# Expert 13's sums merged by GpSimd, expert 14's added by VectorE, tile 0 of the next layer modulated early

## The chip, the core and the metric

One core of a Trainium2 chip runs the whole program. The metric is the device time of one execution, in microseconds. Three runs of the kernel before took 1192.93, 1194.34 and 1195.01 us, median 1194.34.

## What is computed

Two layers of a hybrid backbone over 384 tokens (128 context tokens, 256 latent tokens), width 1024, all in float32:

```
for l in range(2):
    mod = silu(cond) @ w_ada[l] + b_ada[l]              # sh1, sc1, g1, sh2, sc2, g2
    mix, k, v = mixer(rms_norm(x, norm1) * (1 + sc1) + sh1)   # attention and conv branches, gates, w_out
    x = x + g1 * mix
    h = rms_norm(x, norm2) * (1 + sc2) + sh2
    x = x + g2 * moe(h)                                  # 16 experts, top 2 of one group of 4
y = rms_norm(x, final_norm)
```

`moe` is `sum over e of combine[t, e] * (silu(h @ w_gate[e]) * (h @ w_up[e])) @ w_down[e]`. The outputs are y for the 384 tokens, and the context tokens' k and v of each layer.

## The kernel before

The tokens are three tiles of 128 rows (t = 0 is the context, t = 1 and 2 the latent tokens), kept in SBUF as `x_tok` (`x` in the code). Each engine has its own program, written out by hand in the order in which it runs, and the engines meet at semaphores. `full[b]` says that TensorE has filled PSUM bank b, `freed[b]` that it has been read.

**Experts.** The rows that go to an expert are gathered, and all but the widest experts take a form with 64 rows. Experts 0 to 5 write their rows to memory, and they are fetched back later. Experts 6 to 15 are folded back at once: expert e's output rows go back to their tokens by a matmul with a 0/1 matrix (`ownT`, L878 and L879), which leaves six half tiles of 128 x 512 in PSUM (`SUM_BANKS`: bank 0, 1, 4, 7, then 0 and 1 again). VectorE adds each with the token's weight into `nat` (`add_rows`, L1963). This is one expert late: while TensorE does the products of expert e, VectorE adds what expert e - 1 left. In the turn of expert e, VectorE's order is: the low part of the rows of e - 1 (L1947), the 0/1 matrix of expert e (`own_rows`, L1925, three instructions), the sums of tiles 0 and 1 of e - 1 (four instructions), the hidden product of expert e (`hidden`, L1939), the sums of tile 2 (two instructions). TensorE's order is gate (L820), back of tiles 0 and 1 of e - 1, up (L820), two groups of transposes (L831 for the 0/1 matrix, L838 for `hid`), back of tile 2, down (L853). The transposes of `hid` wait for VectorE's L1939.

**The end of a layer.** Once VectorE has taken expert 14's sums of a tile, GpSimd multiplies `nat` by the gate rows `g2b` (L1848) and adds the product to x (L1850), a tile at a time. Expert 15's sums do not go through `nat`: VectorE multiplies each half tile from PSUM by weight and gate into `routed` (L1915), then adds `routed` to x (L1919). ScalarE squares each half tile that is ready (`square_half`, L1369) and takes the root for its tile (L1377), VectorE inverts it and scales a unit matrix by it (`root_out`, L1893 and L1896), TensorE turns and scales x with that matrix (`turn_x`, L802), and ScalarE and VectorE modulate one half of the result each into `hT` (`modulate`, L1387 and L1905). In the kernel before, VectorE adds all expert 15's tiles, with tile 0's root between tile 1's last and tile 2's first half, and both engines start modulating only when all squares and roots are through. The next layer's first product (`qkv_product`, L907) needs tile 0 modulated and comes behind TensorE's turning of tiles 0 and 1.

**The end of the kernel.** There x is normed instead: GpSimd multiplies tiles 0 and 1 by the final norm (L1854), ScalarE multiplies them by 1/rms (L1731), and VectorE does both at once for tile 2 (L2437, two halves). ScalarE issues the four stores.

## Time and profile before

| | |
|---|---|
| runs | 1192.93, 1194.34, 1195.01 us |
| profiled execution | 1193.36 us, its span 1191.6 us |
| TensorE busy | 1096.3 us, 92% of the span |
| VectorE busy | 639.9 us, 54% |
| ScalarE busy | 454.3 us, 38% |
| GpSimd busy | 70.9 us, 6% |
| granted TensorE clock, mean | 0.978 |
| DMA | 319.94 MB, 268 GB/s over the span |

The page gives busy time, the span in 40 slices, the DMA queues, the chain of waits that ended last, and the costliest groups of instructions. PE is TensorE, DVE VectorE, ACT ScalarE, POOL GpSimd. Layer 0's experts end at about 600 us, layer 1's at about 1171 us, so that the change is to be looked for in two stretches of some 40 us each.

### The profile page before, as it was taken

To read this page: it belongs to the slowest core of one execution; us is meant where nothing else is said; L and a number is where in the kernel's file an instruction comes from. 1 tells how busy PE (TensorE), PEld (TensorE's weight loads), DVE (VectorE), ACT (ScalarE), POOL (GpSimd) and SP (SyncE) were. 2 spreads that over 40 slices of the span, in tenths; PEclk is the share of its full clock that TensorE was granted. 3 is DMA by queue.
4 is the path that set the end of the run, shared out by engine and by line. 5 is a ranking of instruction groups with operands and counts; after the bars stand their busy time and mean duration, and the time that the engine had idled before them with its cause. 6 is when DMAs were issued, how large, how long until landed. Compare 5 with 4: busy or idle time off the path is not lost.

```text
span 1191.6 us, 18071 instructions
## 1 busy us (share of the span) xinstructions
PE 1096.3 (92%) x6379; PEld 756.0 (63%) x6380; DVE 639.9 (54%) x1270; ACT 454.3 (38%) x815; POOL 70.9 (6%) x84
## 2 busy tenths in 40 slices
PE   3999889999998999899989988999999999999993
PEld 1799667768873444555469967775987554445551
DVE  0466899876550002554464779997647000245456
ACT  2434666454431122122254265765333221112224
POOL 2000000000100000100230000000001000000006
PEclk9999999999998999899999998999999999999996
DMA  7833655633598999999943364554117999999971
GB/s 305 293 111 126 246 211 203 219 109 109 206 409 340 391 382 418 416 420 421 389 151 107 124 224 170 212 213 177 38 60 295 355 410 424 419 418 419 422 326 54
DMA packets 84821, 319.94 MB, mean 268 GB/s; under 512 B 9409, under 2 KB 41569, under 8 KB 53452
## 3 DMA queue, kind: packets, MB, share of 16 engines
q1 hardware_dynamic: 77104, 302.25, 65.4%
q10 hardware_dynamic: 4428, 9.30, 2.1%
q0 software_dynamic: 3200, 7.26, 1.6%
q8 instruction: 49, 0.80, 0.3%
q14 instruction: 40, 0.33, 0.1%
HBM read 316.54 MB, written 8.95 MB: 273 GB/s over the span
## 4 chain that ended last, share of the span: by engine, by line
PE 59%; DVE 22%; DMA 10%; issue 6%; ACT 2%; DVEq 1%; POOL 0%; SPq 0%; POOLq 0%; ACTq 0%
PE ps L820 10%; PE ps L853 9%; DVE conv L2088 7%; PE ps L823 6%; PE ps L907 5%; PE ps L959 3%; PE ps L960 3%; PE ps L961 3%; PE ps L1173 3%; DMA back_rows<-expert_rows,row_at 3%; DMA ring<-in_w_in 2%; DMA ring<-in_w_e_up 2%; DMA ring<-in_w_ada 2%; DVE w_lo L2104 2%; PE ps L1081 2%
## 5 line engine op out<-in xcount | busy, mean ns | idle before, releaser
L1939 DVE TENSOR_TENSOR hid<-silu,ps 128x256 f32<-128x256 f32 (+1 forms) x32 | 14.8, 463 | 229.7 <-PE ps L820 117.9
L2088 DVE SCALAR_TENSOR_TENSOR conv<-ub,dw,conv 128x414 f32<-128x414 f32 x240 | 137.1, 644 | 0.1
L961 PE MATMUL ps<-h_hi,w_lo 128*128 128x384 f32 x384 | 130.1, 339 | 0.0
L820 PE MATMUL ps<-second,xgT 128*64 128x256 f32 x896 | 106.5, 386 | 4.1 <-issue 4.0
L820 PEld LDWEIGHTS ps<-second,xgT 128*64 128x64 f32 x896 | 65.8, 138 | 45.8 <-issue 20.8
L959 PE MATMUL ps<-h_hi,gate_hi 128*128 128x384 f32 x256 | 90.4, 353 | 0.3 <-DVE w_lo L2104 0.3
L1963 DVE SCALAR_TENSOR_TENSOR nat<-ps,weight,nat 128x512 f32<-128x512 f32 x96 | 66.2, 745 | 41.8 <-PE ps L879 41.8
L960 PE MATMUL ps<-h_lower,gate_hi 128*128 128x384 f32 x256 | 86.9, 339 | 0.0
L961 PEld LDWEIGHTS ps<-h_hi,w_lo 128*128 128x128 f32 x384 | 73.0, 190 | 0.0
L1405 ACT ACTIVATE hidT<-ps 128x256 f32<-128x256 f32 (+1 forms) x32 | 13.4, 417 | 153.4 <-PE ps L838 153.4
L853 PE MATMUL ps<-ring,hidT 128*64 128x512 f32 (+1 forms) x256 | 70.3, 610 | 1.2 <-issue 0.5
L820 PE MATMUL ps<-ring,xgT 128*64 128x256 f32 x576 | 66.3, 381 | 1.5 <-DMA ring<-in_w_e_gate 1.2
L853 PE MATMUL ps<-second,hidT 128*64 128x512 f32 (+1 forms) x256 | 65.2, 596 | 1.2 <-issue 1.1
L907 PE MATMUL ps<-ring,hT 128*128 128x256 f32 x288 | 62.9, 379 | 0.1
L780 PE MATMUL ps<-ring,condT 128*32 128x512 f32 x384 | 49.9, 634 | 12.4 <-DMA ring<-in_w_ada 12.4
L1947 DVE TENSOR_TENSOR orow_lo<-ps,orow_hi 64x512 fp32r<-64x512 f32 (+1 forms) x40 | 27.6, 689 | 60.2 <-ACT orow_hi L1425 55.1
L820 PEld LDWEIGHTS ps<-ring,xgT 128*64 128x64 f32 x576 | 43.3, 137 | 26.1 <-issue 8.6
L907 PEld LDWEIGHTS ps<-ring,hT 128*128 128x128 f32 x288 | 54.4, 190 | 7.8 <-issue 0.5
L959 PEld LDWEIGHTS ps<-h_hi,gate_hi 128*128 128x128 f32 x256 | 49.2, 192 | 6.1 <-issue 3.6
L853 PEld LDWEIGHTS ps<-ring,hidT 128*64 128x64 f32 (+1 forms) x256 | 24.8, 150 | 39.4 <-issue 37.9
L960 PEld LDWEIGHTS ps<-h_lower,gate_hi 128*128 128x128 f32 x256 | 49.3, 193 | 0.0
L1425 ACT ACTIVATE orow_hi<-ps 64x512 fp32r<-64x512 f32 (+1 forms) x40 | 23.7, 592 | 59.8 <-PE ps L853 59.3
(292 smaller groups left out, 2050.9 us busy)
## 6 DMA issues: line engine op xcount, KB each, us to landing
ring<-in_w_ada SPq DMA_DIRECT2D x48, 1024.0 KB, 7.9
second<-in_w_e_gate SPq DMA_DIRECT2D x32, 1024.0 KB, 11.4
second<-in_w_e_up SPq DMA_DIRECT2D x32, 1024.0 KB, 12.5
ring<-in_w_e_gate SPq DMA_DIRECT2D x32, 1024.0 KB, 15.6
second<-in_w_e_down SPq DMA_DIRECT2D x32, 1024.0 KB, 15.9
ring<-in_w_e_up SPq DMA_DIRECT2D x32, 1024.0 KB, 16.0
ring<-in_w_e_down SPq DMA_DIRECT2D x32, 1024.0 KB, 13.6
ring<-in_w_in SPq DMA_DIRECT2D x30, 1024.0 KB, 9.6
```

The costliest lines, as they stand in the source:

```text
L780: last = pe.matmul(ps[32 * j:32 * j + 32, b, :], condT[:, k, :], rows[:, j * 512:(j + 1) * 512], start=(k == 0), stop=(k == KD - 1))
L820: last = pe.matmul(ps[64 * hh:64 * hh + 64, b, 0:256], rows[:, k, 0:64], slots[at][:, o:o + 256], start=(k == 0), stop=(k == KD - 1))
L823: last = pe.matmul(ps[:, b, :], rows[:, k, :], slots[at][:, kk * 512:(kk + 1) * 512], start=(k == 0), stop=(k == KD - 1))
L853: last = pe.matmul(out, cols, slots[4 + part][:, o:o + 512], start=(k == 0), stop=(k == KE - 1))
L907: last = pe.matmul(ps[:, b, 0:256], hT[:, k, t * P:(t + 1) * P], ring[slot_of(l, "qkv", c, 0)][:, k * 256:(k + 1) * 256], start=(k == 0), ...
L959: pe.matmul(ps[:, b, 0:T], upper, hi[:, k, 0:T], start=(k == 0), stop=False)
L960: pe.matmul(ps[:, b, 0:T], upper, lower_rhs(k), start=False, stop=False)
L961: last = pe.matmul(ps[:, b, 0:T], lower[:, o:o + P], hi[:, k, 0:T], start=False, stop=(k == k_tiles - 1))
L1173: last = pe.matmul(ps[:, b, 0:HALF], part[:, t, k * P:(k + 1) * P], place[:, t, half_at * HALF:(half_at + 1) * HALF], start=(i == 0), stop ...
L1947: dve.tensor_tensor(orow_lo[a:z, o:o + 512], ps[a:z, 5 + h, :], orow_hi[a:z, o:o + 512].bitcast(F32), ALU.subtract).then_inc(fr[5 + h], 1)
L1963: dve.scalar_tensor_tensor(sums, ps[:, b, :], weight[:, t, bass.ds(at, 1)], sums, ALU.mult, ALU.add).then_inc(fr[b], 1)
L2088: dve.scalar_tensor_tensor(conv[:, i, :], src, w, conv[:, i, :], ALU.mult, ALU.add).then_inc(tapped, 1)
```

## The change

1. GpSimd's merge of `nat` into x (L1848, L1850) waits for the sums up to expert 13 (`NE - 3`) instead of 14.
2. Expert 14's sums no longer go into `nat`. In expert 15's turn, at the same places in its order, VectorE adds them to x as it does expert 15's: two instructions per half tile (L1915, L1919) instead of one (`add_late`), after GpSimd's merge of that tile.
3. Expert 15's six half tiles come in the order (0,0), (0,1), (1,0), root of tile 0, (1,1), (2,0), root of tile 1. In layer 0 VectorE then modulates tile 0 of the next layer, adds (2,1), and modulates tile 1. ScalarE modulates tile 0 after the fourth of its six squares and tile 1 after the last.
4. At the end of the kernel VectorE alone norms all three tiles (`y_rows`, two halves each of 128 x 512): tile 0 after (2,1), tile 2 and then tile 1 after the last root. GpSimd's L1854 and ScalarE's L1731 are gone. ScalarE issues five stores instead of four.
5. `hT` and `nat`, and what shares their memory, change places in layer 1, so that layer 1's `hT` doesn't lie on layer 0's gate rows and `routed`. The next layer's first stage uses the banks 2, 3, 4, 7, 0, 1 instead of 7, 4, 0, 1, 7, 4.

The diff, cut to its core (renamings of the form `hT` to `home[l].hT` are left out):

```diff
-        layers.append(take(PRE_USES + (NEXT_USES if l + 1 < DEPTH else [])))
+        stages = PRE_USES if l == 0 else [("n1", [2, 3, 4, 7, 0, 1])] + PRE_USES[1:]
+        layers.append(take(stages + (NEXT_USES if l + 1 < DEPTH else [])))
...
+        for l in range(DEPTH):
+            h = Homes()
+            one, other = ("hT_home", "nat_home")[::1 if l % 2 == 0 else -1]
+            h.hT = over(f"hT{l}", one, 0, [P, KD, T], F32)
+            h.nat = over(f"nat{l}", other, 0, [P, NT, D], F32)
...
+            h.g2b = over(f"g2b{l}", one, 0, [P, 2, D], F32)
+            h.routed = over(f"routed{l}", one, 2 * D, [P, 2, 512], F32)
...
@@ scalar @@
-                for t in range(NT):
+                for t in range(NT) if l == 0 else (NT - 1,):
                     modulate("n1", 0, t, l)
...
                 for i in range(2 * NT):
                     act.wait_ge(x_r, l * (4 * NT) + (2 * NT + i + 1))
                     square_half(2 * l + 2, BY_TILE, i)
-                    if l == DEPTH - 1 and i == 3:
-                        y_tile(0)
-            y_tile(1)
-            for h in range(2):
-                act.wait_ge(y_r, h + 1)
-                act.dma_start(A["y_sample"][0, P:2 * P, h * 512:(h + 1) * 512], x[:, NT - 1, h * 512:(h + 1) * 512]).then_inc(y_out, 16)
+                    if l + 1 < DEPTH and i == 3:
+                        act.wait_ge(mod_r, l * 2 + 3)
+                        modulate("n1", 0, 0, l + 1)
+                if l + 1 < DEPTH:
+                    modulate("n1", 0, 1, l + 1)
+            act.wait_ge(y_r, 2)
+            act.dma_start(A["y_prompt"][0], x[:, 0, :]).then_inc(y_out, 16)
+            for i, t in enumerate((2, 1)):
+                for h in range(2):
+                    act.wait_ge(y_r, 2 * i + (h + 3))
+                    act.dma_start(A["y_sample"][0, (t - 1) * P:t * P, h * 512:(h + 1) * 512], x[:, t, h * 512:(h + 1) * 512]
+                                  ).then_inc(y_out, 16)
@@ gpsimd @@
                     for b, u in SUM_BANKS[2 * t:2 * t + 2]:
-                        pool.wait_ge(freed[b], expert_use(b, l, NE - 2) + (u + 1))
+                        pool.wait_ge(freed[b], expert_use(b, l, NE - 3) + (u + 1))
...
-            for t in range(NT - 1):
-                pool.wait_ge(rms_r, 2 * DEPTH * NT + (t + 1))
-                pool.tensor_tensor(x[:, t, :], x[:, t, :], fnormb[:], ALU.mult).then_inc(y_scaled, 1)
@@ vector @@
+            def add_late(tiles):
+                for t in tiles:
+                    dve.wait_ge(x_merged, l * (2 * NT) + 2 * t + 2)
+                    add_routed(full, freed, lambda b: expert_use(b, l, NE - 2), NE - 2, x_late, [(t, 0), (t, 1)])
+            def add_last(halves, signal):
+                for t, h in halves:
+                    dve.wait_ge(x_late, l * (2 * NT) + (2 * t + h + 1))
+                    add_routed(full, freed, lambda b: expert_use(b, l, NE - 1), NE - 1, signal, [(t, h)])
...
-                        add_rows(full, freed, lambda b: expert_use(b, l, before_e), before_e, range(0, 2), before_e == GATHERED)
+                        if e == NE - 1:
+                            add_late(range(0, 2))
+                        else:
+                            add_rows(full, freed, lambda b: expert_use(b, l, before_e), before_e, range(0, 2), before_e == GATHERED)
                         hidden(full, freed, lambda b: expert_use(b, l, e), expert_use(4, l, e) - 1, small)
-                        add_rows(full, freed, lambda b: expert_use(b, l, before_e), before_e, range(2, NT), before_e == GATHERED)
+                        if e == NE - 1:
+                            add_late(range(2, NT))
+                        else:
+                            add_rows(full, freed, lambda b: expert_use(b, l, before_e), before_e, range(2, NT), before_e == GATHERED)
...
                 def no_further():
...
-                    last_rows(x_r)
+                    last_lo()
+                    add_last([(0, 0), (0, 1), (1, 0)], x_r)
                     root_out(2 * l + 2, 0)
-                    last_tile(x_r)
+                    add_last([(1, 1), (2, 0)], x_r)
+                    root_out(2 * l + 2, 1)
+                    if l + 1 < DEPTH:
+                        modulate("n1", 0, 0, l + 1)
+                        add_last([(2, 1)], x_r)
+                        modulate("n1", 0, 1, l + 1)
+                    else:
+                        add_last([(2, 1)], x_r)
+                        y_rows(0)
...
                 usual_or_over(dve, ahead, no_further, further)
-                for t in range(1, NT):
-                    root_out(2 * l + 2, t)
+                root_out(2 * l + 2, NT - 1)
+                if l + 1 == DEPTH:
+                    y_rows(2)
+                    y_rows(1)
```

## Rows read from the trace of the kernel before

**Rows 1.** Timeline of VectorE, layer 1's experts 14 and 15: start us, us, engine, line, names, [idle before].
```profile
1145.62 2.73 DVE L1963 SCALAR_TENSOR_TENSOR nat<-ps,weight,nat 128x512 f32<-128x512 f32 x4 [1.51 <-PE ps L879]
...
1157.19 0.68 DVE L1925 TENSOR_SCALAR own<-count,rank_at 128x128 f32<-128x128 f32 x3
1159.39 2.72 DVE L1963 SCALAR_TENSOR_TENSOR nat<-ps,weight,nat 128x512 f32<-128x512 f32 x4 [1.52 <-PE ps L879]
1163.43 0.42 DVE L1939 TENSOR_TENSOR hid<-silu,ps 128x256 f32<-128x256 f32 x1 [1.32 <-issue]
```

**Rows 2.** Timeline of VectorE, layer 0's experts 14 and 15.
```profile
572.20 2.73 DVE L1963 SCALAR_TENSOR_TENSOR nat<-ps,weight,nat 128x512 f32<-128x512 f32 x4 [1.48 <-PE ps L879]
...
588.01 2.73 DVE L1963 SCALAR_TENSOR_TENSOR nat<-ps,weight,nat 128x512 f32<-128x512 f32 x4 [3.41 <-PE ps L879]
592.37 0.42 DVE L1939 TENSOR_TENSOR hid<-silu,ps 128x256 f32<-128x256 f32 x1 [1.62 <-issue]
```

**Rows 3.** Timeline of GpSimd, both layers' merges: the first of each, the last of layer 1.
```profile
589.60 2.36 POOL L1848 TENSOR_TENSOR nat<-nat,g2b 128x1024 f32<-128x1024 f32 x1 [88.48 <-DVE nat L1963]
...
1160.97 2.37 POOL L1848 TENSOR_TENSOR nat<-nat,g2b 128x1024 f32<-128x1024 f32 x1 [86.24 <-DVE nat L1963]
...
1172.93 2.68 POOL L1850 TENSOR_TENSOR x_tok<-x_tok,nat 128x1024 f32<-128x1024 f32 x1
```

**Rows 4.** Timeline of VectorE, expert 15's sums and what follows in layer 0.
```profile
600.65 0.75 DVE L1915 SCALAR_TENSOR_TENSOR routed<-ps,weight,g2b 128x512 f32<-128x512 f32 x1 [1.06 <-PE ps L879]
...
602.11 0.74 DVE L1915 SCALAR_TENSOR_TENSOR routed<-ps,weight,g2b 128x512 f32<-128x512 f32 x1
602.89 2.07 DVE L1919 SCALAR_TENSOR_TENSOR x_tok<-routed,ones,x_tok 128x512 f32<-128x512 f32 x1
...
607.97 0.28 DVE L1896 TENSOR_SCALAR diag<-ident,rstd 128x128 f32<-128x128 f32 x1
...
612.67 1.36 DVE L1905 TENSOR_SCALAR hT<-ps,coef,mod 128x128 f32<-128x128 f32 x4
```

**Rows 5.** Timeline of ScalarE there: one root, the modulation.
```profile
605.75 0.29 ACT L1377 ACTIVATE rms<-ssq,half_ms 128x1 f32<-128x1 f32 x1
...
612.26 2.90 ACT L1387 ACTIVATE hT<-ps,mod,coef 128x128 f32<-128x128 f32 x8
```

**Rows 6.** Timeline of TensorE there: turning of tiles 0, 1, first product.
```profile
608.40 3.03 PE L802 MATMUL ps<-diag,x_tok 128*128 128x128 f32 x16 [2.74 <-DVE diag L1896]
611.69 2.46 PE L802 MATMUL ps<-diag,x_tok 128*128 128x128 f32 x16 [0.26 <-DVE diag L1896]
614.28 3.69 PE L907 MATMUL ps<-ring,hT 128*128 128x256 f32 x16
```

**Rows 7.** Timeline of VectorE, the end of the kernel.
```profile
1171.72 0.75 DVE L1915 SCALAR_TENSOR_TENSOR routed<-ps,weight,g2b 128x512 f32<-128x512 f32 x1 [1.07 <-PE ps L879]
...
1186.27 1.41 DVE L2437 SCALAR_TENSOR_TENSOR x_tok<-x_tok,rstd,fnormb 128x512 f32<-128x512 f32 x2
```

**Rows 8.** Timeline of ScalarE's queue: the last stores.
```profile
1187.21 0.35 ACTq L1734 DMA_DIRECT2D out_y_sample<-x_tok  x1
1187.60 1.28 ACTq L1746 DMA_DIRECT2D out_y_sample<-x_tok  x2
```

**Rows 9.** DMA of window 1170 to 1192: GB/s in 40 slices of 0.55 us.
```profile
GB/s 0 0 0 0 0 0 0 0 0 0 0 0 30 0 0 0 0 0 0 0 0 0 0 0 290 402 261 0 0 0 15 0 82 395 410 365 380 276 0 0
```

**Rows 10.** Windows of 2 us: PE busy and PEclk (granted clock) matter here.
```profile
598.00:600.00 2.00, 0.15 (x2) 0.18 (x4) 1.38 (x2) 1.96 (x3) 2.00 (x2) 1.00 1.06 353
600.00:602.00 2.00, 2.00 (x12) 1.00 (x11) 1.31 (x2) 0.27 (x2) 1.92 (x2) 1.00 1.09 360
...
608.00:610.00 2.00, 1.60 (x11) 1.63 (x12) 1.97 (x4) 1.18 (x4) 0.00 (x0) 0.80 0.60 193
610.00:612.00 2.00, 1.74 (x8) 1.48 (x8) 1.47 (x4) 1.53 (x6) 0.00 (x0) 0.50 0.08 27
612.00:614.00 2.00, 2.00 (x16) 1.96 (x15) 1.70 (x6) 1.97 (x7) 0.00 (x0) 0.85 0.02 9
```

More of the change, by code:

```diff
@@ L191, in build @@
         x = sb("x_tok", [P, NT, D])
[L192 to L193 removed]
+        sb("hT_home", [P, KD, T])
+        sb("nat_home", [P, NT, D])
         qkv = sb("qkv", [P, NT, 768])
@@ L274, in build @@
         xgT = over("xgT", "probs", 0, [P, KD, P], F32)
-        xgT_odd = over("xgT_odd", "nat", 0, [P, KD, P], F32)
-        out_rows = [over(f"out_rows{b}", "nat", (1 + b) * D, [P, D], F32) for b in range(2)]
-        back_rows = [over("back_rows0", "qkv", 0, [P, D], F32), over("back_rows1", "hT", 2 * D, [P, D], F32)]
         count768 = late_over("count768", [P, ROWS])[:]
@@ L1384, in modulate @@
                 c = min(t, 1)
-                dst = hT if which == 0 else h2T
+                dst = home[l].hT if which == 0 else h2T
                 for k in range(4):
@@ L1902, in modulate @@
                 c = min(t, 1)
-                dst = hT if which == 0 else h2T
+                dst = home[l].hT if which == 0 else h2T
                 for k in range(4):
@@ L1958, in add_rows @@
                         dve.wait_ge(fs[b], n_of(b) + (u + 1))
-                        sums = nat[:, t, 512 * h:512 * h + 512]
+                        sums = home[l].nat[:, t, 512 * h:512 * h + 512]
                         if anew:
@@ L2011, in _ @@
                     coefficients(0, 0)
-                for t in range(NT):
+                for t in range(NT) if l == 0 else (NT - 1,):
                     modulate("n1", 0, t, l)
```

143 lines of the change are left out of this document (68 added, 75 removed).

## The prediction

> **What bounds the kernel now.** The page comes first: TensorE is busy for 92% of the span, but the change touches no matmul, so the question is what TensorE waits for in two short stretches. The chain of waits and the timelines of the engines give them. In each layer's turn of expert 15 the chain runs through TensorE's products, VectorE's hidden product (start 592.37 in layer 0, 1163.43 in layer 1, [rows 1, 2]), the transposes, the down product and VectorE's low rows, to the first of expert 15's sums, at 600.65 and 1171.72 [rows 4, 7]. I call that instant S. From the hidden product to S it is 8.28 and 8.29 us. After S the chain is VectorE's sums, then in layer 0 squares, root, turning and modulation up to TensorE's first product at 614.28 (S + 13.63) [rows 6], and in layer 1 the last norm and the stores, up to the span's end at 1191.6 (S + 19.88). So any delay of the hidden product of expert 15 counts in full, and so does what is saved after S. Both are changed, in opposite directions and in both layers.
>
> **Expert 14's sums cost two instructions a half tile.** One sum into `nat` comes every 0.66 us (four in 2.73 us, of which the last takes 0.75) [rows 2]. A half tile by L1915 and L1919 takes 602.11 - 600.65 = 1.46 us, 0.78 to the second instruction and 0.68 to the next half tile [rows 4]. Four of them stand ahead of the hidden product.
> Layer 0: from 588.01, four times 1.46 end the queue at 593.85. The hidden product started at 592.37, so it is late by 1.5 us, provided that GpSimd is through. GpSimd now starts one expert earlier: 589.60 - (588.01 - 572.20) = 573.79 [rows 2, 3]. Its instructions follow at (1172.93 - 1160.97)/5 = 2.39 us [rows 3], so the six end at 573.79 + 5 x 2.39 + 2.36 = 588.1. The first addition to x is at 588.79: just free of it.
> Layer 1: the turns are shorter. GpSimd starts at 1160.97 - (1159.39 - 1145.62) = 1147.20, its fifth instruction runs from 1156.8 to 1159.1, its sixth from 1159.15 to 1161.5. Here it meets VectorE. What that does is seen in L1919, whose operands all lie in SBUF: it takes 0.75 us alone, but 2.07 where it started at 602.89 beside a merge [rows 4], so it waits until GpSimd's instruction is nearly over (about 0.2 us before its end) and then runs. Instructions that read PSUM don't wait: the hidden product takes its 0.42 us at 1163.43 in the middle of a merge [rows 1, 3]. So the first addition of expert 14, at 1159.39 + 0.78 = 1160.17, waits until about 1161.3, 1.1 us. No row shows the three instructions of the next 0/1 matrix (L1925, 0.68 us, at 1157.19) beside a merge [rows 1]. At least they don't wait: then the queue ends at 1159.39 + 5.84 + 1.1 = 1166.3, and the hidden product is late by 2.9. In the middle they wait once, for the fifth instruction, until 1158.9, which pushes the first sum to 1159.5 and the sixth merge to 1159.45, so that its lock ends at 1161.6 and the hidden product comes at 1159.5 + 5.84 + 1.3 = 1166.65, late by 3.2. At most the sixth merge slips in behind the first of the three, the other two wait for it, and the sums start at 1161.8: late by 4.2. I take 3.2, since L1925 also has its operands in SBUF, like the row at 602.89, and since its three instructions overlap each other (0.68 us for three).
> The Trainium skill, "SBUF — State Buffer", in its rules on the shared port pair, states that a VectorE instruction with two SBUF inputs, or a copy or tensor_scalar in a two-port mode, is fully blocked by a GpSimd instruction that reads SBUF, whichever started first keeping the pair to its end. The trace agrees with it for L1919 (2.07 against 0.75 us). By that rule L1925 would be blocked too, which is the middle case, and the rule speaks against this change, which moves the merges over VectorE's queue in expert 15's turn. Without it the term would be 2.9.
> The sums of tile 2 stand behind the hidden product and cost nothing: two half tiles are 2.9 us, from some 1.6 us after it, and the low rows are due 5.8 us after it. If that cover were gone, they would cost 1.5 us.
>
> **TensorE's clock.** In layer 1 TensorE ends up at 1163.3 and then waits for the hidden product for some 3.3 us, with one short group of transposes in it. An idle stretch of 2.74 us ahead of 608.40 [rows 6] was followed by windows with a granted clock of 0.80, 0.50 and 0.85 [rows 10]; with 0.50 the level of 1.2 GHz, that is (0.20 + 0.50 + 0.15) x 2 / 0.5 = 3.4 us at 1.2 GHz, in which at most 1.7 us of work at 2.4 GHz is lost. A window with 0.15 us of work in 2 us [rows 10] was followed by clock 1.00, so it isn't certain. After the longer wait in layer 1 I expect the fall, and its stretch to lie partly over the wait: 1.3 us, bounds 0 and 1.7. In layer 0 the wait is only 1.5 us longer and broken by the same transposes: 0.
>
> **After S in layer 0.** The addition stalled at 602.89 loses its 1.3 us, since no merge is left. Tile 0's root stands behind three half tiles, at S + 4.38; its root is ready, since a root is through 1.08 us after its tile's last addition (602.89 + 2.07 = 604.96 to 606.04) [rows 4, 5], which is S + 4.1. Its matrix starts at S + 4.6, TensorE's turning 0.43 us later (607.97 to 608.40), at S + 5.0 instead of S + 7.75. Tile 1's root is at S + 4.78 + 2 x 1.46 = S + 7.70, its turning at S + 8.33. It takes 2.46 us as in [rows 6], at a lowered clock, and ends at S + 10.8. Meanwhile VectorE modulates tile 0 from S + 8.1 for 1.36 us, and ScalarE from S + 7.4 for half of 2.90 us [rows 4, 5]: both are through by S + 9.5, before TensorE is free. The first product starts at S + 10.9 instead of S + 13.63, a gain of 2.7. At full clock both turnings are shorter by some 0.5 us: 3.2. I take 2.9. The same 2.9 us pass to tile 2, whose turning stands behind the product, and to the rest of the layer, where TensorE runs without a gap. The loads hang on TensorE's use of the ring and move with it.
>
> **After S in layer 1.** Nothing of GpSimd is left there, so three stalls of the kind at 602.89 [rows 4], 1.3 us each, are gone. VectorE: three half tiles, root, two half tiles, root (S + 7.5), (2,1) at S + 7.67, tile 0's norm S + 9.1 to 10.5, the last root at S + 10.45 (ready, since (2,1) is added by S + 9.2 and 1.08 us follow). Then tile 2 and tile 1, four halves at 0.66 from S + 10.8, where before two began at 1186.27 = S + 14.55 [rows 7]. The last is through at S + 13.5, and its store is issued there, where before the last was issued at about 1188.24 = S + 16.5 [rows 8]: a gain of 3.0 if the time from issue to end stays 3.4 us. But the stores before were held by bandwidth: 1 MB from 1187.9 to 1190.7 at 365 to 410 GB/s [rows 9], though issued from 1187.21 on. Now tile 0's 0.5 MB flows from S + 11.35, the rest (issued 0.65 us apart) behind it, and 1.57 MB at 390 GB/s end at S + 15.4; with the 0.9 us that came behind the last byte before, S + 16.3. Gain 3.6, bounds 3.0 and 4.0 (stores that keep up with their issue). The fourth and fifth halves on VectorE cost nothing more than this, and ScalarE's and GpSimd's share is gone.
>
> **The sum.** Layer 0: + 1.5 - 2.9 = -1.4. Layer 1: + 3.2 + 1.3 - 3.6 = +0.9. Together -0.5 us. The change of memory places and banks costs 0: the same banks are freed in time by sums and hidden products long past. Against the profiled execution of 1193.36 (span 1191.6 and 1.76 around it) that is 1192.9; the median of the runs is 0.98 higher, and 1194.34 - 0.5 gives 1193.8.
>
> **Rivals.** (a) The clock holds in expert 15's turn: without the 1.3, -1.8, 1192.5. For it: the window at 598. Against it: the wait of 3.3 us is longer than any gap shown. (b) Everything at its good bound: L1925 doesn't wait, the turnings run at full clock, the stores keep up: 1.5 - 3.2 + 2.9 - 4.0 = -2.8, 1191.5. (c) GpSimd's sixth merge slips in between VectorE's: 4.2 for 3.2 and some 0.3 in layer 0, +1.3 on the sum: 1195.1. (d) The early modulation doesn't do what it says: something else (tile 1's turning at half clock, a weight chunk) holds the first product where it was, and only the stall of 1.3 us is gained in layer 0: +1.6 on the sum, 1195.4. (e) Slower: TensorE's clock falls behind each gap that the change lengthens or moves, in expert 15's turn of both layers and again between the turnings and the first product of layer 1, each costing up to 1.7 us: -1.8 + 5.1 = +3.3, 1197.6. It decides from the second full stretch on. For it: 3.4 us of lowered clock in [rows 10] at just this place; against it: in layer 0 TensorE's gaps after S get shorter, not longer.
>
> **How the numbers follow.** Forecast 0.40; (a) 0.25; (b) 0.10; (c) 0.08; (d) 0.07; (e) 0.10. About 0.2% (2.4 us) is what a measurement of this kernel can tell from no change. Faster by more than that: (b) and the good half of (a)'s spread, 0.20. Slower: (e) and the bad ends of (c) and (d), 0.14. Within: 0.66. The range leaves out most of (e) above and the end of (b) below: 1190.9 to 1196.8.
>
> **What would show it.** The two instructions per half tile at expert 15's place, with the hidden product 1.5 and 3.2 us later against the end of up; a long L1925 or L1919 in layer 1 only; a granted clock under 1 around its down product; six sums without a stall after S; the first product of layer 1 at S + 10.9; the end at S + 16.3. It would be wrong if waiting VectorE instructions delayed more than their own length, or if a gap on TensorE in layer 0 fell at the slow clock.

## The result, and the profile after

| | before | after |
|---|---|---|
| runs of this comparison | 1192.93 us median (1192.4 to 1195.01, five runs) | 1198.42 us median (1195.59 to 1201.1, five runs) |
| profiled execution | 1193.36, span 1191.6 | 1195.59, span 1193.9 |
| granted TensorE clock, mean | 0.978 | 0.981 |

The ratio is 1.0041 with a 95% interval of 1.0025 to 1.0058: slower by 0.4%, some 5 us. The forecast was 1193.8, its range ended at 1196.8. The profiled execution is the fastest of the five after; its span is 2.3 us longer than that of before. A second profile of the same kernel, below, is 3.7 us longer still.

The page of the kernel after shows the same TensorE work (before: 1096.3 us) and 13 us more of VectorE (before: 639.9):

```profile
span 1193.9 us, 18090 instructions
PE 1095.7 (92%) x6379; PEld 755.6 (63%) x6380; DVE 652.7 (55%) x1286; ACT 452.0 (38%) x813; POOL 65.1 (5%) x82
```

In the code after, the 0/1 matrix is L1941, the two instructions of a half tile L1919 and L1923, the hidden product L1955, the low rows L1963, sums into `nat` L1979, the returned rows L2389, back L890 and L891, down L865, the turning L814, the first product L919, the last norm L2421. Other kernels below differ from these by a few lines.

VectorE's timeline, layer 1, experts 14 and 15 (start, us, engine, line):

```profile
1142.72 1.41 DVE L1963 TENSOR_TENSOR orow_lo<-ps,orow_hi 64x512 fp32r<-64x512 f32 x2 [5.55 <-issue]
...
1155.35 1.41 DVE L1963 TENSOR_TENSOR orow_lo<-ps,orow_hi 64x512 fp32r<-64x512 f32 x2 [3.00 <-ACT orow_hi L1437]
1156.80 4.37 DVE L1941 TENSOR_SCALAR own<-count,rank_at 128x128 f32<-128x128 f32 x3
1161.19 0.75 DVE L1919 SCALAR_TENSOR_TENSOR routed<-ps,weight,g2b 128x512 f32<-128x512 f32 x1
...
1166.99 0.41 DVE L1955 TENSOR_TENSOR hid<-silu,ps 128x256 f32<-128x256 f32 x1
1168.87 0.75 DVE L1919 SCALAR_TENSOR_TENSOR routed<-ps,weight,g2b 128x512 f32<-128x512 f32 x1 [1.47 <-PE ps L891]
...
1171.11 0.75 DVE L1923 SCALAR_TENSOR_TENSOR x_tok<-routed,ones,x_tok 128x512 f32<-128x512 f32 x1
1174.43 1.41 DVE L1963 TENSOR_TENSOR orow_lo<-ps,orow_hi 64x512 fp32r<-64x512 f32 x2 [2.57 <-ACT orow_hi L1437]
1176.90 0.75 DVE L1919 SCALAR_TENSOR_TENSOR routed<-ps,weight,g2b 128x512 f32<-128x512 f32 x1 [1.06 <-PE ps L891]
```

GpSimd's timeline beside it, the first and the last two of its six merge instructions (called the first to the sixth merge below):

```profile
1146.70 2.37 POOL L1857 TENSOR_TENSOR nat<-nat,g2b 128x1024 f32<-128x1024 f32 x1 [73.79 <-DVE nat L1979]
...
1156.21 2.36 POOL L1857 TENSOR_TENSOR nat<-nat,g2b 128x1024 f32<-128x1024 f32 x1
1158.65 2.43 POOL L1859 TENSOR_TENSOR x_tok<-x_tok,nat 128x1024 f32<-128x1024 f32 x1
```

The three instructions of the 0/1 matrix, 0.68 us before [rows 1], take 4.37: they wait for the fifth merge, and the sixth starts at 1158.65 between them and holds the others until 1161.1. The Trainium skill, "SBUF — State Buffer", SBUF: two separate sides, states that VectorE and GpSimd share a pair of SBUF ports, which is held for one instruction at a time while the other engine blocks. The trace agrees, and it shows that the port pair changes hands between two instructions of a group. The same three instructions take 4.21 us in layer 0 (585.39 to 587.8 is the sixth merge there).

VectorE's timeline, layer 0, expert 15 and the turning:

```profile
583.70 4.21 DVE L1941 TENSOR_SCALAR own<-count,rank_at 128x128 f32<-128x128 f32 x3
587.94 0.75 DVE L1919 SCALAR_TENSOR_TENSOR routed<-ps,weight,g2b 128x512 f32<-128x512 f32 x1
...
593.75 0.41 DVE L1955 TENSOR_TENSOR hid<-silu,ps 128x256 f32<-128x256 f32 x1
...
601.17 1.41 DVE L1963 TENSOR_TENSOR orow_lo<-ps,orow_hi 64x512 fp32r<-64x512 f32 x2 [2.41 <-ACT orow_hi L1437]
603.65 0.75 DVE L1919 SCALAR_TENSOR_TENSOR routed<-ps,weight,g2b 128x512 f32<-128x512 f32 x1 [1.07 <-PE ps L891]
...
608.19 0.29 DVE L1901 TENSOR_SCALAR diag<-ident,rstd 128x128 f32<-128x128 f32 x1
```

TensorE's timeline in the two layers, and windows of 2 us with the granted clock (PEclk, the third figure from the end; 1.00 is 2.4 GHz, 0.50 is 1.2 GHz):

```profile
595.61 4.90 PE L865 MATMUL ps<-ring,hidT 128*64 128x512 f32 x16
...
608.63 2.02 PE L814 MATMUL ps<-diag,x_tok 128*128 128x128 f32 x16
611.92 2.02 PE L814 MATMUL ps<-diag,x_tok 128*128 128x128 f32 x16 [1.27 <-DVE diag L1901]
613.78 3.62 PE L919 MATMUL ps<-ring,hT 128*128 128x256 f32 x16
...
1166.44 0.52 PE L843 MATMUL ps<-ident,own 128*128 128x128 f32 x3 [3.52 <-DVE routed L1919]
...
1168.70 5.08 PE L865 MATMUL ps<-ring,hidT 128*64 128x512 f32 x16
```

```profile
594.00:596.00 2.00, 1.79 (x8) 0.88 (x10) 0.38 (x2) 1.31 (x3) 0.00 (x0) 0.69 0.84 243
596.00:598.00 2.00, 2.00 (x6) 0.47 (x4) 1.94 (x3) 0.40 (x2) 0.00 (x0) 0.50 0.97 300
...
1168.00:1170.00 2.00, 2.00 (x8) 0.66 (x10) 1.09 (x2) 1.64 (x3) 0.00 (x0) 0.55 0.04 8
1170.00:1172.00 2.00, 2.00 (x8) 0.57 (x6) 1.83 (x3) 0.00 (x0) 0.00 (x0) 0.60 0.00 0
```

The clock fell in the down product of both layers (4.90 and 5.08 us instead of the 3.65 of before). And the end, VectorE's last norm and the stores' queue:

```profile
1187.52 2.74 DVE L2421 SCALAR_TENSOR_TENSOR x_tok<-x_tok,rstd,fnormb 128x512 f32<-128x512 f32 x4
```

```profile
1187.44 0.37 ACTq L1750 DMA_DIRECT2D out_y_prompt<-x_tok  x1
1188.30 2.45 ACTq L1754 DMA_DIRECT2D out_y_sample<-x_tok  x4
```

**The two traces against each other.** TensorE runs the same 6379 matmuls in the same order in both, so each matmul's start can be subtracted from its fellow's. After minus before, us, with S as in the prediction (603.65 and 1176.90 after; 600.65 and 1171.72 before):

| stretch | after - before | forecast |
|---|---|---|
| up to layer 0's expert 15 | -0.2 | 0 |
| layer 0: hidden product (593.75 - 592.37, plus 0.2) | +1.6 | +1.5 |
| layer 0: hidden product to S (9.90 - 8.28) | +1.6 | 0 |
| layer 0: S to the first product (10.13 - 13.63) | -3.5 | -2.9 |
| in between, up to 1140 | -1.2 | 0 |
| layer 1, expert 14's turn, at 1142 | +1.4 | 0 |
| layer 1: hidden product (1166.99 - 1163.43, plus 0.4) | +4.0 | +3.2 |
| layer 1: hidden product to S (9.91 - 8.29) | +1.6 | +1.3 |
| layer 1: S to the end (17.0 - 19.88) | -2.9 | -3.6 |
| sum | +2.4 | -0.5 |

Without the two rows of luck (-0.2 and -1.2) the terms add up to +3.8. The second profile of the same kernel, below, gives +4.9 by the same reckoning, with 1.2 us more between hidden product and S in layer 1. The medians are 5.5 us apart here, and 4.2 in the second comparison of the two kernels below.

The -1.2 is mostly luck of one execution, 1.0 of it between 950 and 970: before has a granted clock of 0.69 and 0.50 in the windows from 960 to 964, after has 1.00 there. The +1.4 has no counterpart in the prediction. The low rows of expert 13, the first row of VectorE's fence above, stand behind 5.55 us of idle time that nothing in the profile ends, and start some 2.6 us late. What VectorE does just then is in the DMA queues. Of 1138 to 1146 us the view lists for the kernel after, beside the weights' queue,

```profile
q14 instruction: 2, 0.02, 0.5%
```

and for the kernel before no such line: two fetches of VectorE's own instructions, 8 KB each, at 1139.32 and 1144.34. In the straight code of layer 1, from 690 to 780 us, such fetches follow each other after 124 to 130 recorded instructions in the traces of this case, so that 8 KB are 128 instructions. The next VectorE instruction of any kind, the register load that begins the turn, is at 1141.24, 1.92 us after the first fetch.

### The profile page after: what moved, and what is told of

The parts are those of the page before. It is cut to its first block, busy times and chain, and to the rows that moved or that the text cites. A ratio compares the mean times of both kernels' runs of the same rounds, so it can differ in the third digit from the quotient of the medians.

```text
span 1193.9 us, 18090 instructions
## 1 busy us (share of the span) xinstructions
PE 1095.7 (92%) x6379; PEld 755.6 (63%) x6380; DVE 652.7 (55%) x1286; ACT 452.0 (38%) x813; POOL 65.1 (5%) x82
## 4 chain that ended last, share of the span: by engine, by line
PE 59%; DVE 24%; issue 6%; DMA 6%; ACT 2%; DVEq 1%; SPq 0%; POOL 0%; POOLq 0%; ACTq 0%
PE ps L832 10%; PE ps L865 9%; DVE conv L2104 7%; PE ps L835 6%; PE ps L919 5%; PE ps L971 3%; PE ps L972 3%; PE ps L973 3%; PE ps L1185 3%; DMA back_rows<-expert_rows,row_at 3%; DMA ring<-in_w_in 2%; DVE w_lo L2120 2%; PE ps L1091 2%; PE ps L1092 2%; PE ps L1093 2%
## 5 line engine op out<-in xcount | busy, mean ns | idle before, releaser
L1955 DVE TENSOR_TENSOR hid<-silu,ps 128x256 f32<-128x256 f32 (+1 forms) x32 | 14.8, 463 | 223.9 <-PE ps L832 116.7
L1979 DVE SCALAR_TENSOR_TENSOR nat<-ps,weight,nat 128x512 f32<-128x512 f32 x84 | 57.9, 744 | 33.3 <-PE ps L891 33.3
L865 PE MATMUL ps<-ring,hidT 128*64 128x512 f32 (+1 forms) x256 | 71.4, 619 | 1.1 <-issue 0.3
L865 PE MATMUL ps<-second,hidT 128*64 128x512 f32 (+1 forms) x256 | 65.2, 596 | 1.1 <-issue 0.9
L919 PE MATMUL ps<-ring,hT 128*128 128x256 f32 x288 | 62.8, 379 | 0.0
L1963 DVE TENSOR_TENSOR orow_lo<-ps,orow_hi 64x512 fp32r<-64x512 f32 (+1 forms) x40 | 27.6, 689 | 61.9 <-ACT orow_hi L1437 49.7
L919 PEld LDWEIGHTS ps<-ring,hT 128*128 128x128 f32 x288 | 54.4, 190 | 7.5 <-issue 0.2
L865 PEld LDWEIGHTS ps<-ring,hidT 128*64 128x64 f32 (+1 forms) x256 | 24.7, 152 | 40.9 <-issue 39.4
```

Of the source, the lines that this page charges most:

```text
L865: last = pe.matmul(out, cols, slots[4 + part][:, o:o + 512], start=(k == 0), stop=(k == KE - 1))
L919: last = pe.matmul(ps[:, b, 0:256], home[l].hT[:, k, t * P:(t + 1) * P], ring[slot_of(l, "qkv", c, 0)][:, k * 256:(k + 1) * 256], start=(k ...
L1963: dve.tensor_tensor(orow_lo[a:z, o:o + 512], ps[a:z, 5 + h, :], orow_hi[a:z, o:o + 512].bitcast(F32), ALU.subtract).then_inc(fr[5 + h], 1)
L1979: dve.scalar_tensor_tensor(sums, ps[:, b, :], weight[:, t, bass.ds(at, 1)], sums, ALU.mult, ALU.add).then_inc(fr[b], 1)
```

## The experiments

Four questions were open: does the loss sit in expert 15's turn alone; how much of it is TensorE's clock; what are the late VectorE instructions elsewhere; and what does the merge that slips in cost. In all runs below the kernel before ran beside it, and ratios are to it.

### Each half of the change alone, the clock, and the kernel again

The changed end alone (parts 3, 4 and 5 of the change), from the kernel after:

```diff
-                        pool.wait_ge(freed[b], expert_use(b, l, NE - 3) + (u + 1))
+                        pool.wait_ge(freed[b], expert_use(b, l, NE - 2) + (u + 1))
...
-                        if e == NE - 1:
-                            add_late(range(0, 2))
-                        else:
-                            add_rows(full, freed, ...)
+                        add_rows(full, freed, ...)
```

> The changed kernel without parts 1 and 2: expert 14's sums go into nat again and GpSimd merges behind them; the new order behind S, the early modulation, the last norm on VectorE, and the exchanged memory stay. My theory: the loss sits in expert 15's turn alone, and the part behind S is a gain. In the changed kernel it was 3.5 us in layer 0 and 2.9 in layer 1; here the last merge again stalls one addition in each layer (1.3 us), so 2.2 + 1.6 = 3.8 us less than before, ratio 0.997, and the hidden product of expert 15 where it was before. Rival: the early modulation, the other banks or the exchanged memory cost something elsewhere (the changed kernel's runs lie up to 5 us above its profiled one): then this one is at 1.000 or above, and its runs spread like those of the changed kernel.

Measured: 1197.71 us median (12 runs), ratio 1.0023 [1.0012, 1.0035]. The gain was there and went away again: TensorE was 3.3 us ahead of the kernel before until 1080 us, 3.1 behind at 1100. The rows are VectorE's and TensorE's at expert 10:

```profile
1083.99 2.60 DVE L2390 SCALAR_TENSOR_TENSOR nat<-back_rows,row_w,nat 128x1024 f32<-128x1024 f32 x2 [4.20 <-issue]
```

```profile
1089.66 0.90 PE L890 MATMUL ps<-orow_hi,ownT 64*128 64x512 f32 x2 [4.04 <-DVE orow_lo L1964]
...
1091.77 5.79 PE L832 MATMUL ps<-second,xgT 128*64 128x256 f32 x32
```

VectorE takes the returned rows 4.20 us after its last instruction (0.8 in the kernel before, behind the rows' landing), TensorE waits 4.04 us instead of 0.63, and its clock falls behind the wait: the next products take 5.79 us instead of 3.67. Two fetches stand beside it, at 1082.0 and 1087.0, and VectorE's next instruction comes 1.94 us after the first of them. So the theory that the whole loss is in expert 15's turn fell.

The changed sums alone (parts 1 and 2), from the kernel after: `root_out`, `modulate`, the last norm, memory and banks as before, and

```diff
-                    add_last([(0, 0), (0, 1), (1, 0)], x_r)
-                    root_out(2 * l + 2, 0)
-                    add_last([(1, 1), (2, 0)], x_r)
-                    ...
+                    add_last([(0, 0), (0, 1), (1, 0), (1, 1)], x_r)
+                    root_out(2 * l + 2, 0)
+                    add_last([(2, 0), (2, 1)], x_r)
```

> The kernel before with parts 1 and 2 alone: merge from expert 13 on, expert 14's sums added in two instructions per half tile. My theory: S comes 3.2 us later in layer 0 and 5.6 in layer 1, as in the changed kernel (hidden product 1.6 and 4.0 us later, the rest is TensorE at half clock in the down product), and one stall of 1.3 us behind S is gone in each layer: +6.2 us, ratio 1.0052. Rival: if the loss is in the part behind S or in the memory, this is at +3.2 or less. In the trace: three instructions of the 0/1 matrix over 4 us, a granted clock near 0.5 to 0.7 in the down product of both layers.

Measured: 1204.09 us median (6 runs), ratio 1.0076 [1.0059, 1.0094], 9 us, where 6.2 were expected. From the low rows of expert 14 to S layer 1 took 24.2 us (1161.13 to 1185.33) instead of the 15.97 of before; the 0/1 matrix took 4.49. Of the rest of the loss 1.7 us are low rows that came late beside two fetches, at 1103.8 and 1108.8. Two more fetches stand at 1178.6 and 1181.0, beside the low rows of expert 15, which start 1.99 us after the down product's end instead of 0.65, some 1.3 us late. So the sums do what was expected, and about 3 of the 9 us come from where VectorE's code lies, not from them.

TensorE kept busy while it waits for expert 15's hidden product, by multiplications into a bank that is free then and read by nobody:

```diff
                         up(small)
+                        if over is not None:
+                            pe.wait_ge(freed[2], expert_use(2, l, NE - 1) + 1)
+                            stay_busy(2, 4 if l + 1 < DEPTH else 14)
                         turn_own()
```

> The changed kernel, with dummy products (512 columns, bfloat16, into bank 2 after ScalarE has read it) between expert 15's up product and the transposes: 4 in layer 0, 14 in layer 1, which fill TensorE's wait for VectorE. If the clock fell because of that wait, the down products are back from 4.90 and 5.08 us to 3.65, and the kernel is 2.6 to 3.2 us under the changed one of this batch; the hidden product stays where it is. Rival: the clock falls for another reason (time of the execution, the gaps before), then the down products stay near 5 us and the time with them, or a dummy queued too long delays the transposes (at most 0.5 us).

and, on the same chip, the changed kernel again, as it is:

> The changed kernel once more, for a second trace and for the other three on the same chip. Its five runs lay from 1195.59 to 1201.10 and the one with a trace was the lowest. Theory: about 1.004 again, and a trace of some 1198 shows further falls of the clock, 1.7 us each, at places that vary with the run; by the rival (work that is really longer, such as other stalls of VectorE) the trace shows longer stretches at full clock.

Measured: 1199.19 (8 runs), ratio 1.0037 [1.0025, 1.005], and 1198.6 (7 runs), 1.0039 [1.0024, 1.0055]. No difference that the intervals would show, where 2.6 to 3.2 us were expected. The dummies did what they were for, since the down product took 3.65 us in both layers, but the low rows did not follow it. Layer 1 of the busy kernel, VectorE's hidden product and low rows, and TensorE's down product:

```profile
1171.09 0.41 DVE L1958 TENSOR_TENSOR hid<-silu,ps 128x256 f32<-128x256 f32 x1
...
1178.03 1.41 DVE L1966 TENSOR_TENSOR orow_lo<-ps,orow_hi 64x512 fp32r<-64x512 f32 x2 [2.29 <-ACT orow_hi L1440]
```

```profile
1172.59 3.65 PE L865 MATMUL ps<-ring,hidT 128*64 128x512 f32 x16
```

From hidden product to low rows it is 6.94 us (6.95 in layer 0), 5.81 before in both layers, with the same down product; the low rows of the kernel before in layer 1:

```profile
1169.24 1.41 DVE L1947 TENSOR_TENSOR orow_lo<-ps,orow_hi 64x512 fp32r<-64x512 f32 x2 [2.79 <-ACT orow_hi L1425]
```

ScalarE's rows were there (it started on them at 1176.27, and before the low rows followed such a start by 0.62 us). What is in the way is VectorE itself: its last addition of tile 2 ends 2.29 us ahead of the low rows, and no trace here has less than 2.28 at this place. The slower clock costs only what exceeds this: hidden product to S takes 9.42 busy and 9.90 after. In the second profile of the changed kernel, where the clock was at 0.50 for longer,

```profile
1172.00:1174.00 2.00, 2.00 (x6) 0.50 (x6) 1.97 (x3) 0.42 (x2) 0.00 (x0) 0.50 0.00 0
1174.00:1176.00 2.00, 2.00 (x6) 0.47 (x4) 0.86 (x2) 0.00 (x0) 0.00 (x0) 0.50 0.01 4
```

the down product took 5.76 and the same stretch 11.13. That is 1.2 of the 3.7 us between the two profiles of one kernel; 1.9 more are between 950 and 980, where the first had its luck. In layer 0 of this second profile the clock held: the down product took 3.65 and the low rows still came 6.96 us behind the hidden product. So the fall of the clock in layer 0 belongs to one execution and the 1.14 us of VectorE's queue to both.

To test VectorE's queue, the four instructions of tile 2 went behind the low rows, in the busy kernel:

```diff
-                        if e == NE - 1:
-                            add_late(range(2, NT))
-                        else:
+                        if e < NE - 1:
                             add_rows(full, freed, ...)
...
                     by_narrow(dve, last_narrow, lambda small: rows_lo(...))
+                    add_late(range(2, NT))
```

> The changed kernel with TensorE kept busy in expert 15's wait, and with the first sums of tile 2 (expert 14's, four VectorE instructions) moved from behind the hidden product to behind the low rows of expert 15. With TensorE kept busy the clock held, but the low rows still came 6.94 and 6.95 us behind the hidden product, 5.81 before the change. Theory 'VectorE's queue': the four instructions (2.98 us, from 1.67 us behind the hidden product) and the 2.3 us that VectorE needs from the last of them to the low rows set it: with them out of the way the low rows start 5.8 us behind the hidden product in both layers. Rival 'the low rows wait for something of TensorE or ScalarE': still 6.9 us. The first sum of expert 15 then stands behind the four instructions, some 5.3 us after the low rows' start instead of 2.48, so that the kernel is some 3 us slower as a whole; the start of the low rows alone is what it is run for.

Measured, one run: span 1199.1. VectorE's rows in layer 1:

```profile
1172.05 0.41 DVE L1958 TENSOR_TENSOR hid<-silu,ps 128x256 f32<-128x256 f32 x1
1177.86 1.41 DVE L1966 TENSOR_TENSOR orow_lo<-ps,orow_hi 64x512 fp32r<-64x512 f32 x2 [5.39 <-ACT orow_hi L1440]
```

5.81 us, and 5.81 in layer 0 (595.54 to 601.35): the stretch is back to what it was before. So 1.14 of the 1.6 us between hidden product and S are VectorE's queue, in each layer, and about 0.5 the clock, in the first profile. The clock's price in layer 1 differs from one execution to the next: 0.5 and 1.7 us in the two profiles of the changed kernel, 2.4 in the run of the next section (11.86 for the stretch).

### The merge that slips in

```diff
                     pool.wait_ge(x_merged, l * (2 * NT) + (2 * t + 1))
+                    if t == NT - 1:
+                        pool.wait_ge(own_r, l * BACK + (NE - 1 - (GATHERED - 2)))
                     pool.tensor_tensor(x[:, t, :], x[:, t, :], home[l].nat[:, t, :], ALU.add)
```

> The changed kernel, where GpSimd's sixth merge of a layer waits until VectorE's three instructions for expert 15's 0/1 matrix are through, so that it can't start between them. Theory 'the sixth merge slips in' (rival c of the prediction): these three take 2.3 us or less in layer 1 instead of 4.37 and 0.7 in layer 0 instead of 4.21; the first sum behind them is then held by the sixth merge in place of it, so that expert 15's hidden product in layer 1 is 0.5 to 1.0 us earlier, late by 3.2 instead of 4.0. Rival 'VectorE is blocked for the whole of GpSimd's work, in whatever order': the hidden product comes no earlier.

Measured, one run (1199.06). VectorE, layer 1:

```profile
1158.95 2.23 DVE L1943 TENSOR_SCALAR own<-count,rank_at 128x128 f32<-128x128 f32 x3
1161.21 0.75 DVE L1921 SCALAR_TENSOR_TENSOR routed<-ps,weight,g2b 128x512 f32<-128x512 f32 x1
1162.00 2.24 DVE L1925 SCALAR_TENSOR_TENSOR x_tok<-routed,ones,x_tok 128x512 f32<-128x512 f32 x1
```

The matrix takes 2.23 us instead of 4.37, the wait for the sixth merge moves to the first addition (2.24 instead of 0.75), as the prediction's middle case had it. From the low rows of expert 14 to the hidden product it is 11.00 us (1157.51 to 1168.51) instead of 11.64. In layer 0 the matrix took 2.10, not the 0.7 expected, since it still waits for the fifth merge. The merge that slips in costs 0.64 us in layer 1.

### Where VectorE's code lies

The two fetches close together, called the pair from here on, stood at another place in each of the three versions, and at the same instruction in both profiles of the changed kernel. The versions differ in one thing that no instruction shows: how many VectorE instructions stand ahead of layer 1's experts. If that decides, the kernel before must be made slower by instructions that are never executed. They went into the branch for overfull experts, which this input does not take:

```diff
                 def further():
+                    if l == 0:
+                        for _ in range(16):
+                            dve.memset(full_f[:], 0.0)
                     last_rows(x_over)
```

> The kernel before with 16 VectorE instructions added in a branch that is never taken: no executed instruction changes, but VectorE's code of layer 1 lies 16 instructions further on, as in the kernel with the changed end alone. Theory 'place of the code': around layer 1's expert 10 (1080 to 1090 us) two instruction fetches of VectorE's queue come 5 us apart, the additions of returned rows start some 2 us late behind them, TensorE waits some 4 us there, and the time is 3 to 6 us above the kernel before: ratio 1.003 to 1.005. Rival 'an earlier arrival collides with the returned rows' (nothing arrives earlier here), or 'something in the changed end itself': no such pair of fetches, 1.000.

Measured: 1198.38 (11 runs), ratio 1.003 [1.0014, 1.0047]. Slower, with no executed instruction changed. But the pair stood at 1099.1 and 1104.1, a turn later than expected, where the low rows came late:

```profile
1102.52 1.41 DVE L1947 TENSOR_TENSOR orow_lo<-ps,orow_hi 64x512 fp32r<-64x512 f32 x2 [5.81 <-issue]
```

The same for the other two kernels, with 112 instructions in the changed end alone, and 84 in the changed kernel:

> The kernel with the changed end alone (early modulation, last norm by VectorE) with 112 never executed VectorE instructions added, so that the code of layer 1 lies again as in the kernel before, counted modulo the 128 instructions of one fetch. Theory 'place of the code': no pair of fetches 5 us apart between 1070 and 1150 us, no wait of 4 us at expert 10, and the gains of the changed end (1.4 us in layer 0, 1.5 us or more at the end, and about 1 us in between) are kept: ratio 0.997, some 3.8 us below the kernel before. Rival 'the changed end itself costs it': ratio 1.002 as without the added instructions.

> The changed kernel with 84 never executed VectorE instructions added: its VectorE code of layer 1 lies modulo 128 as that of the kernel before. Theory 'place of the code': the late low rows of expert 13 (5.55 us before them, 2.6 too many) are gone, 1.4 us or more below the changed kernel, ratio 1.002 to 1.003; what is left of the loss is expert 15's turn with its sums (3.2 and 5.6 us late) against the gains behind them (3.5 and 2.9). Rival 'only expert 15's turn counts': ratio 1.004, as the changed kernel.

Measured: 1197.57 (11 runs), ratio 1.0016 [1.0004, 1.0028], and 1203.09 (5 runs), 1.0064 [1.0047, 1.0082]. Both misses: not 0.997 and not better than the changed kernel, but worse than it. Both had the pair at expert 10, as the changed end alone. In the straight code of layer 1, where a fetch comes every 128 instructions, both had their fetches 13 or 14 recorded instructions earlier than the kernel before, the padded kernel before 37 to 41. All three fit, the last one roughly, if the padding counts for its own number and 16 more. That rule was made from these three runs; the next three test it:

> The kernel with the changed end alone, with 96 never executed VectorE instructions instead of 112. In the run with 112 the fetches of layer 1's straight code stood 13 recorded VectorE instructions earlier than in the kernel before, as in the kernel without any padding; in the padded kernel before (16) they stood 37 to 41 earlier, where 16 was meant. All fit if the added branch counts for some 16 instructions more than are written in it. Theory 'place of the code', corrected by this: with 96 the fetches stand as in the kernel before, no two come 5 us apart between 1020 and 1150 us, TensorE has no wait of 4 us at expert 10, and the time is 3 to 4 us below the kernel before: ratio 0.997. Rival 'the changed end has its own cost at expert 10': the pair stands at 1082 and 1087 us again, 1.002.

> The changed kernel with 68 never executed VectorE instructions, which by the same count puts its fetches of layer 1 where the kernel before has them. Theory 'place of the code': no low rows or additions of returned rows held before 1160 us, 1.4 us or more below the changed kernel: ratio 1.001 to 1.003; what is left of the loss is expert 15's turn. Rival: as the changed kernel, 1.004, or as with 84 instructions, 1.006.

> Control: the kernel before with 112 never executed VectorE instructions in the same place, which by the corrected count is 128, one whole fetch. Theory 'place of the code': fetches where the kernel before has them, ratio 1.000. Rival 'any padding costs time, whatever its length': 1.003, as with 16.

Measured: 1190.9 (9 runs), ratio 0.9966 [0.9952, 0.998]; 1197.89 (9 runs), 1.003 [1.0016, 1.0045]; 1196.06 (12 runs), 1.0007 [0.9996, 1.0018], all three as expected. In none of the three is there a pair between 1020 and 1160, and the returned rows come on time again. VectorE in the changed end with 96:

```profile
1082.62 2.60 DVE L2390 SCALAR_TENSOR_TENSOR nat<-back_rows,row_w,nat 128x1024 f32<-128x1024 f32 x2 [0.93 <-DMA back_rows<-expert_rows,row_at]
```

Ten kernels by this, the fetches in layer 1's experts from the trace's list of transfers, the cost there from TensorE's starts against the kernel before:

```
kernel                    shift   pair of fetches    late                   cost us
before                      0     none               -                      -
before + 112              128     none               -                      -
changed end + 96          128     none               -                      -
changed kernel + 68       128     none               -                      -
changed end                16     1082.0, 1087.0     returned rows, e. 10   6.4
changed end + 112         144     1083.9, 1088.9     returned rows, e. 10   5.9
changed kernel + 84       144     1086.8, 1091.8     returned rows, e. 10   6.5
changed sums               28     1103.8, 1108.8     low rows               1.7
before + 16                32     1099.1, 1104.1     low rows               1.7
changed kernel             44     1139.3, 1144.3     low rows, expert 13    1.4
```

Shift is the number of VectorE's instructions ahead of layer 1's experts, less that of the kernel before. Equal shifts modulo 128 give equal places. The run with tile 2's sums behind the low rows moved the code too, to a shift of 34, and its pair stands at 1102.9 and 1107.9, at the same instruction as with 28 and 32; its low rows came late in the same way. In all seven kernels with a pair in layer 1's experts VectorE's next instruction comes 1.92 to 1.96 us after the first fetch of the pair. The kernel before + 16 has, like the changed sums, two more fetches close together (1166.8 and 1169.2) beside the low rows of expert 15, and lost another 2.4 us there: the low rows are 1.2 us late, and the cause of the rest stays open.

The same stall stands in layer 0 of every kernel here, the one before included. There the pair is at 477.1 and 482.1, and VectorE takes expert 10's returned rows as late as the changed end alone does in layer 1:

```profile
479.21 2.61 DVE L2373 SCALAR_TENSOR_TENSOR nat<-back_rows,row_w,nat 128x1024 f32<-128x1024 f32 x2 [4.24 <-issue]
```

The padding lies behind layer 0's experts and can't move it: in all 14 traces the idle time at this place is 4.19 to 4.45 us. What it costs in layer 0, and whether padding ahead of it would win that back, was not tried.

The Trainium skill, "Runtime: NRT & Kernel Launch", Instruction fetch mechanics, states that instructions are fetched ahead in sequence, and that a taken branch to a target outside the fetched blocks stalls until its block is there. The trace agrees with the mechanism: all these late instructions are in expert turns, where VectorE's code branches over the variants for narrow and wide experts that are not taken, and in each of them VectorE's next instruction comes 1.8 to 2.0 us after the start of a fetch. The page gives blocks of 16 KiB, that is 256 instructions; on VectorE's queue the packets are of 8 KB, 128 instructions apart in straight code, and a shift of 128 gives the place of no shift, so here the measurement decides for 128.

## Why the prediction was wrong

**Three steps of the sum failed; the largest is "The sums of tile 2 stand behind the hidden product and cost nothing".** That term was put at 0 and measured 1.14 us in each of the two layers, since VectorE's queue, and not TensorE's down product, then decides when the low rows start. Next comes a term that the sum does not have: outside expert 15's turn and what follows it, everything was put at 0, and 1.4 us were lost in expert 14's turn to a fetch of VectorE's instructions. The third is "In the middle they wait once", 0.8 us too little. The forecast of the two gains behind S was nearly right. Term by term:

- **Layer 0, hidden product + 1.5**: measured 1.6. Right, but with luck: the term asks only whether the first addition clears GpSimd's last instruction, and leaves out that the three instructions of the matrix, at 583.70, stand beside two merges (rival (c) alone put some 0.3 us on that). They took 4.21 us and ended as the first sum was due (587.94 against 588.01 before).
- **Layer 1, hidden product + 3.2**: measured 4.0. Rival (c) is what happened, the sixth merge in between VectorE's three, forecast at 4.2. With it held back 3.3 was measured (3.96 - 0.64), where 3.2 was forecast. (c) had a chance of 0.08, and its condition, whether a group of overlapping instructions keeps the port pair, was in no row.
- **"The sums of tile 2 stand behind the hidden product and cost nothing"**: failed, 1.14 us in each layer. The two half tiles take 2.98 us from 1.67 us behind the hidden product, which I had; what I left out are the 2.3 us that VectorE spends between two turns without a busy instruction. In the kernel before the same step lies within a gap of 2.79 us, in which VectorE waits for ScalarE anyway. 1.67 + 2.98 + 2.29 = 6.94 against 5.81 due.
- **The clock, 1.3 in layer 1 and 0 in layer 0**: in the first profile it fell in both, but costs about 0.5 in each, since VectorE's queue was next. In layer 0 the fall was not expected; in the second profile it did not come before the low rows. In layer 1 it came in both, and cost 1.7 in the second (11.13 - 9.42), the prediction's upper bound. Rival (e) named three falls at 1.7; two of them came in the first profile, at another price, and its time (1197.6) is near the measured one for other reasons than it gave.
- **After S in layer 0, -2.9**: measured -3.5, better than the bound of 3.2, as both turnings ran at 2.02 us. Of it 2.2 are the early modulation, which gained that also without the changed sums (changed end with 96: +1.64 before expert 15, -0.60 behind the first product), and 1.3 the stalled addition.
- **After S in layer 1, -3.6**: measured -2.9. VectorE kept its plan (last norm from S + 10.62, through at S + 13.36; forecast 10.8 and 13.5). The stores did not: their bytes flowed from about 1188.2 to 1192.5, 1.57 MB in 4.3 us instead of 4.05, and 1.4 us came behind them instead of 0.9.
- **Everything else, 0**: VectorE's code ahead of layer 1's experts is 28 instructions longer from `add_late` and 16 from the rest. That moved a stall into expert 14's turn: +1.4. The prediction's only sentence on costs of this kind is "The change of memory places and banks costs 0", and nothing here contradicts that one.

Together: -0.5 forecast; +0.8 for the merge, +2.3 for tile 2's sums in two layers, -0.3 for the clock (two times 0.5 for 1.3), -0.6 and +0.7 after S, +1.4 for the fetch, and -1.4 outside, mostly luck, give +2.4 within the rounding. That the profiled execution is only 2.3 us longer is that luck and a short fall of the clock; the medians are 4.2 and 5.5 us apart in the two comparisons.

**What each half is worth**, with the code at the same place modulo 128: the changed end gains 4.0 us by the medians (1190.9 against 1194.94). The changed kernel with 68 takes 7.0 us more than that (1197.89); by the traces its sums cost 3.2 + 6.0 in expert 15's turns and save 1.3 of stalled additions behind each, 6.6. The rule of the Trainium skill, "SBUF — State Buffer", SBUF: two separate sides, that spoke against the change was right: the trace shows the block three times, at 583.70, 1156.80 and, with the merge held back, at 1162.00. The version that beats both kernels is the changed end with GpSimd merging up to expert 14 as before, and its code where it causes no pair: 0.3% faster than before.

**Open**: why an added branch counts 16 instructions more than are written in it; why the two fetches of a pair are 5.0 us apart in layer 1, whatever the kernel (5.0 to 5.3 in layer 0); what the pair in layer 0 costs; and whether another order of tile 2's sums could keep the gain of both halves. What a shift does at other values was not tried.

## What to carry to other kernels

Count an engine's queue with the shortest gaps that the trace has at that place, not by the sum of its instructions alone: between two turns with branches and register loads VectorE needs 2.3 us here that no busy row shows. Work that is moved earlier on one engine must be laid over what the engine beside it does there, instruction by instruction, where both read SBUF. And where a change is worth a few us, compare the instruction fetches of the two traces in code that branches: here code that is never executed made a kernel 0.3% slower, and 96 such instructions turned another from 0.2% slower into 0.3% faster.

## What was not expected of the hardware

- VectorE's fetches of 8 KB decide a matter of 1.4 to 6.5 us by where its code lies; a pair of them stands 5.0 us apart, and VectorE is idle for 2.6 to 3.5 us more than without it (5.55 for 3.00 us, 4.34 for 0.83). The kernel before has such a pair too, in layer 0.
- A GpSimd instruction of 2.4 us starts between two of three overlapping VectorE instructions of 0.68 us together, which then take 4.2 to 4.5 us.
- TensorE's clock fell in layer 0 behind a wait broken by transposes and 1.15 us at its longest in one execution (down product 4.90 us) and held in the other (3.65), and in layer 1 the level of 0.50 lasted longer in the second (down product 5.76 and 5.08 us).
